# Ones on TensorE before the memory lands, the second weight unit by rows of 128, and one small load on another queue

### What does this kernel compute?

```python
def rmsnorm(x, g):
    y = x * lax.rsqrt(jnp.mean(x * x, axis=-1, keepdims=True) + RMS_EPS)
    return y * g

def mem_cross_attention(h, mem_n, w_q, w_kv, w_o):
    q = (h @ w_q).reshape(B, S, X_HEADS, X_HEAD_DIM)
    k, v = jnp.split(mem_n @ w_kv, 2, axis=-1)      # w_kv: 2048 x 1024 per layer
    ...

for i in range(DEPTH):                               # DEPTH = 2
    h = h + mixer[i](rmsnorm(h, norm_mix[i]))        # swa_sink_attention, diff_attention
    mem_n = rmsnorm(mem, norm_mem[i])
    h = h + mem_cross_attention(rmsnorm(h, norm_cross[i]), mem_n, x_w_q[i], x_w_kv[i], x_w_o[i])
    h = h + conv_ffn(rmsnorm(h, norm_ffn[i]), ...)
return rmsnorm(h, norm_final)
```

### What does the change do?

TensorE waits for the tile of ones and multiplies it by itself 12 times into a part of PSUM that the kernel overwrites later, ahead of its first wait for a load, and 9 times more behind the transposes of the first memory quarter. The second weight unit and the second quarter are split and multiplied in four pieces of 128 rows, as the first were; the transposes of quarters three and four follow units one and two as before. The load of the norm weights of the memory is issued on ScalarE's queue as its second load and no longer on SyncE's queue as its first.

```diff
--- before.py
+++ after.py
@@ -432,9 +432,6 @@
             def by_rows(w):
                 return w.rearrange("(k p) n -> p k n", p=P)
 
-            sp.dma_start(stage[0:32, 0:P], norm_mem.rearrange("l (c f) -> (l c) f", f=P))\
-                .then_inc(mem_gain_landed, 16)
-
             def load_tokens(dst, src, cg, landed):
                 sp.dma_start(dst[cg], src[0, :, 512 * cg:512 * cg + 512].rearrange("(b p) n -> p b n", p=P))\
                     .then_inc(landed[cg], 16)
@@ -556,6 +553,12 @@
 
         @block.tensor
         def _(pe):
+            def keep_busy(n):
+                for i in range(n):
+                    pe.matmul(PD[:, 0:P], ones[:], ones[:], start=True, stop=True)
+
+            pe.wait_ge(ones_ready, 1)
+            keep_busy(12)
             pe.wait_ge(ident_landed, 16)
 
             pe.wait_ge(mem_gain_landed, 16)
@@ -581,28 +584,28 @@
               ins.then_inc(tables_turned, 1)
 
             turn_tokens(mem_tokens, mem_landed, 0, PC)
-            pe.wait_ge(ones_ready, 1)
-
-            for k in range(4):
-                if k < 3:
-                    pe.wait_ge(first_x_lo, k + 1)
-                    pe.wait_ge(first_lo, k + 1)
-                else:
-                    pe.wait_ge(x_lo, 1)
-                    pe.wait_ge(lo_ready, 1)
-                for m in range(4):
-                    w = slice(m * P, (m + 1) * P)
-                    ins = triple(pe, PA[:, m * SEQ:(m + 1) * SEQ], whi[:, 0, k, w], wlo[:, 0, k, w],
-                                 xhi[:, k], xlo[:, k], start=m % 2 == 0 and k == 0, stop=False)
-                if k == 3:
-                    ins.then_inc(units_used, 1)
-                if k == 0:
-                    turn_tokens(mem_tokens, mem_landed, 1, PD)
+            keep_busy(9)
+
+            for u in range(2):
+                for k in range(4):
+                    pe.wait_ge(first_x_lo if k < 3 else x_lo, 3 * u + k + 1 if k < 3 else u + 1)
+                    pe.wait_ge(first_lo if k < 3 else lo_ready, 3 * u + k + 1 if k < 3 else u + 1)
+                    for m in range(4):
+                        w = slice(m * P, (m + 1) * P)
+                        ins = triple(pe, PA[:, m * SEQ:(m + 1) * SEQ], whi[:, u, k, w], wlo[:, u, k, w],
+                                     xhi[:, 4 * u + k], xlo[:, 4 * u + k],
+                                     start=m % 2 == 0 and u == 0 and k == 0, stop=False)
+                    if k == 3:
+                        ins.then_inc(units_used, 1)
+                    if u == 0 and k == 0:
+                        turn_tokens(mem_tokens, mem_landed, 1, PD)
+                pe.wait_ge(mem_copied, u + 1)
+                turn_tokens(mem_tokens, mem_landed, u + 2, pair[2 + u])
             for l in range(DEPTH):
                 if l == 1:
                     pe.wait_ge(mem_kv, 1)
                 for kq in range(KQ):
-                    if l == 1 or kq > 0:
+                    if l == 1 or kq > 1:
                         pe.wait_ge(x_lo, 4 * X_MEM[l] + kq + 1)
                         proj_unit(pe, B_MEM + 2 * l, kq, PA, xhi, xlo, kq, kq == 0, kq == 3)\
                             .then_inc(units_used, 1)
@@ -610,9 +613,6 @@
                         pe.wait_ge(gains_landed, 48)
                         pe.wait_ge(mem_copied, 3)
                         pe.transpose(PC[:, 0:P], stage[:, 0:P], ident[:]).then_inc(gains_turned, 1)
-                    if l == 0 and kq < 2:
-                        pe.wait_ge(mem_copied, kq + 1)
-                        turn_tokens(mem_tokens, mem_landed, kq + 2, pair[2 + kq])
                     if l == 1 and kq == 0:
                         pe.wait_ge(x_copied, 2)
                         turn_tokens(x_tokens, x_landed, 2, PD)
@@ -1124,6 +1124,8 @@
         @block.scalar
         def _(act):
             act.dma_start(ident[:], const_ident).then_inc(ident_landed, 16)
+            act.dma_start(stage[0:32, 0:P], norm_mem.rearrange("l (c f) -> (l c) f", f=P))\
+                .then_inc(mem_gain_landed, 16)
             for n, a in ((1, norm_cross), (2, norm_mix), (3, norm_ffn)):
                 act.dma_start(stage[32 * n:32 * n + 32, 0:P], a.rearrange("l (c f) -> (l c) f", f=P))\
                     .then_inc(gains_landed, 16)
@@ -1131,14 +1133,16 @@
             act.activation(warm[:, 0, 0:1], ones[:, 0:1], ACT.Copy)
 
             act.wait_ge(gains_copied, 1)
-            for k in range(4):
-                act.wait_ge(first_copied if k < 3 else mem_copied, k + 1 if k < 3 else 1)
-                act.activation(xhi[:, k], memT[:, k], ACT.Copy, scale=gain(G_MEM[0] + k))\
-                   .then_inc(first_x_hi if k < 3 else x_hi, 1)
-                if k == 0:
-                    act.wait_ge(raw_landed[0], 16)
-                act.activation(whi[:, 0, k], raw[:, 0, k], ACT.Copy).then_inc(first_hi if k < 3 else hi_ready, 1)
-            for cg in range(1, 4):
+            for u in range(2):
+                for k in range(4):
+                    c = 4 * u + k
+                    act.wait_ge(first_copied if k < 3 else mem_copied, 3 * u + k + 1 if k < 3 else u + 1)
+                    act.activation(xhi[:, c], memT[:, c], ACT.Copy, scale=gain(G_MEM[0] + c))\
+                       .then_inc(first_x_hi if k < 3 else x_hi, 1)
+                    if k == 0:
+                        act.wait_ge(raw_landed[u], 16)
+                    act.activation(whi[:, u, k], raw[:, u, k], ACT.Copy).then_inc(first_hi if k < 3 else hi_ready, 1)
+            for cg in range(2, 4):
                 hi_unit(act, 0, cg)
                 act.wait_ge(mem_copied, cg + 1)
                 x_hi_quarter(act, memT, G_MEM[0], cg)
@@ -1535,22 +1539,22 @@
                 dve.tensor_copy(memT[:, 4 * cg:4 * cg + 4].rearrange("p c t -> p (c t)"), pair[2 + cg % 2][:])\
                    .then_inc(mem_copied, 1)
 
-            dve.wait_ge(turned, 1)
-            for k in range(4):
-                dve.tensor_copy(memT[:, k], PC[:, k * SEQ:(k + 1) * SEQ])\
-                   .then_inc(first_copied if k < 3 else mem_copied, 1)
-            dve.wait_ge(gains_copied, 1)
-            for k in range(4):
-                dve.wait_ge(first_x_hi if k < 3 else x_hi, k + 1 if k < 3 else 1)
-                dve.scalar_tensor_tensor(out=xlo[:, k], in0=memT[:, k], scalar=gain(G_MEM[0] + k),
-                                         in1=xhi[:, k].bitcast(F32), op0=ALU.mult, op1=ALU.subtract)\
-                   .then_inc(first_x_lo if k < 3 else x_lo, 1)
-                dve.wait_ge(first_hi if k < 3 else hi_ready, k + 1 if k < 3 else 1)
-                dve.tensor_tensor(wlo[:, 0, k], raw[:, 0, k], whi[:, 0, k].bitcast(F32), ALU.subtract)\
-                   .then_inc(first_lo if k < 3 else lo_ready, 1)
-            lo_unit(dve, 0, 1)
-            copy_mem(1)
-            x_lo_quarter(dve, X_MEM[0], memT, G_MEM[0], 1)
+            for u in range(2):
+                dve.wait_ge(turned, u + 1)
+                for k in range(4):
+                    dve.tensor_copy(memT[:, 4 * u + k], pair[2 + u][:, k * SEQ:(k + 1) * SEQ])\
+                       .then_inc(first_copied if k < 3 else mem_copied, 1)
+                if u == 0:
+                    dve.wait_ge(gains_copied, 1)
+                for k in range(4):
+                    c = 4 * u + k
+                    dve.wait_ge(first_x_hi if k < 3 else x_hi, 3 * u + k + 1 if k < 3 else u + 1)
+                    dve.scalar_tensor_tensor(out=xlo[:, c], in0=memT[:, c], scalar=gain(G_MEM[0] + c),
+                                             in1=xhi[:, c].bitcast(F32), op0=ALU.mult, op1=ALU.subtract)\
+                       .then_inc(first_x_lo if k < 3 else x_lo, 1)
+                    dve.wait_ge(first_hi if k < 3 else hi_ready, 3 * u + k + 1 if k < 3 else u + 1)
+                    dve.tensor_tensor(wlo[:, u, k], raw[:, u, k], whi[:, u, k].bitcast(F32), ALU.subtract)\
+                       .then_inc(first_lo if k < 3 else lo_ready, 1)
             for cg in (2, 3):
                 lo_unit(dve, 0, cg)
                 copy_mem(cg)
```

### Where does the old version spend its time?

The page is one execution under the profiler, slowest core; times in us unless marked ns, Lnnn a source line. Parts: engine busy times, 40 slices in busy tenths (PEclk is TensorE's granted clock), DMA queues, the critical chain, the costliest instruction groups (busy, mean ns, idle before and its releaser), DMA issues.

```text
span 2375.1 us, 36027 instructions
## 1 busy us (share of the span) xinstructions
PE 2339.3 (98%) x14782; PEld 2086.9 (88%) x14782; DVE 1737.1 (73%) x1956; ACT 1184.9 (50%) x1368; POOL 8.5 (0%) x19
## 2 busy tenths in 40 slices
PE   8999999999999999999999999999999999999998
PEld 7999989888888888888999999889888888888887
DVE  7767667877777777777966766887767676666667
ACT  6645456644444444444544444556544444444444
POOL 1000000000000000000000000000000000000000
PEclk9999999999999999999999999999999999999999
DMA  8544434555555555555464654445555555555552
GB/s 302 194 160 144 142 124 142 199 191 185 195 186 188 195 183 193 189 184 193 161 199 137 196 163 157 159 142 178 191 183 193 194 178 194 193 188 183 194 191 93
DMA packets 213533, 424.99 MB, mean 179 GB/s; under 512 B 6944, under 2 KB 7232, under 8 KB 213312
## 3 DMA queue, kind: packets, MB, share of 16 engines
q1 hardware_dynamic: 212464, 421.57, 53.3%
q0 software_dynamic: 688, 1.97, 0.3%
q10 hardware_dynamic: 288, 0.11, 0.0%
HBM read 421.53 MB, written 2.10 MB: 178 GB/s over the span
## 4 chain that ended last, share of the span: by engine, by line
PE 93%; DVE 4%; ACT 1%; DMA 0%; issue 0%; SPq 0%; ACTq 0%; DVEq 0%
PE pair L370 34%; PE pair L372 17%; PE pair L341 13%; PE pair L343 13%; PE pair L342 13%; DVE wlo L258 1%; PE pair L691 0%; DMA raw<-in_x_w_kv 0%; ACT whi L250 0%; DVE h L408 0%; PE pair L680 0%; DVE pbuf L1670 0%; PE pair L670 0%; PE pair L667 0%; PE pair L1018 0%
## 5 line engine op out<-in xcount | busy, mean ns | idle before, releaser
L258 DVE TENSOR_TENSOR wlo<-raw,whi 128x2048 fp32r<-128x2048 f32 x395 | 902.9, 2288 | 344.3 <-ACT whi L250 343.5
L250 ACT ACTIVATE whi<-raw 128x2048 fp32r<-128x2048 f32 x395 | 755.0, 1914 | 671.1 <-PE pair L372 404.0
L370 PE MATMUL pair<-xx,whi 128*128 128x512 f32 x2880 | 1001.6, 393 | 1.2
L372 PE MATMUL pair<-xx,wlo 128*128 128x256 f32 x2880 | 801.4, 278 | 0.0
L370 PEld LDWEIGHTS pair<-xx,whi 128*128 128x128 f32 x2880 | 539.5, 187 | 127.5 <-issue 5.2
L372 PEld LDWEIGHTS pair<-xx,wlo 128*128 128x128 f32 x2880 | 542.2, 188 | 0.1
L341 PE MATMUL pair<-xx,whi 128*128 128x256 f32 x1184 | 341.9, 289 | 6.7 <-DVE wlo L1549 2.6
L343 PE MATMUL pair<-xx,wlo 128*128 128x256 f32 x1184 | 335.5, 283 | 0.0
L342 PE MATMUL pair<-xx,whi 128*128 128x256 f32 x1184 | 335.4, 283 | 0.0
L341 PEld LDWEIGHTS pair<-xx,whi 128*128 128x128 f32 x1184 | 227.4, 192 | 14.2 <-issue 9.4
L342 PEld LDWEIGHTS pair<-xx,whi 128*128 128x128 f32 x1184 | 227.5, 192 | 1.2 <-issue 1.0
(11 more groups left out here) (215 smaller groups left out, 2617.3 us busy)
## 6 DMA issues: line engine op xcount, KB each, us to landing
raw<-in_ffn_w_up SPq DMA_DIRECT2D x176, 1024.0 KB, 5.0
raw<-in_ffn_w_down SPq DMA_DIRECT2D x88, 1024.0 KB, 5.0
raw<-in_diff_w_qkv SPq DMA_DIRECT2D x48, 1024.0 KB, 5.1
raw<-in_swa_w_qkv SPq DMA_DIRECT2D x20, 1024.0 KB, 5.1
raw<-in_x_w_kv SPq DMA_DIRECT2D x16, 1024.0 KB, 7.6
raw<-in_swa_w_o SPq DMA_DIRECT2D x16, 1024.0 KB, 5.0
raw<-in_diff_w_o SPq DMA_DIRECT2D x16, 1024.0 KB, 5.1
raw<-in_x_w_q SPq DMA_DIRECT2D x8, 1024.0 KB, 5.3
```

The lines of the kernel that those rows point to most:

```text
L250: act.activation(whi[:, s], raw[:, s], ACT.Copy).then_inc(hi_ready, 1)
L258: dve.tensor_tensor(wlo[:, s], raw[:, s], whi[:, s].bitcast(F32), ALU.subtract)\
L370: pe.matmul(banks[m], whi[:, s, k, w], act2[:, c].rearrange("p a t -> p (a t)"), start=c == 0, stop=False, skip_group_check=True)
L372: ins = pe.matmul(banks[m][:, 0:SEQ], wlo[:, s, k, w], act2[:, c, 0], start=False, stop=last and k == 3, skip_group_check=True)
```

### What were the times without the change?

| | |
|---|---|
| time, median of 3 | 2378.32 us (2377.74 to 2379.59) |
| the profiled execution | 2376.9 us, span 2375.1 us |
| TensorE busy | 2339.3 us (98%) |
| VectorE busy | 1737.1 us (73%) |
| ScalarE busy | 1184.9 us (50%) |
| chain that ended last | TensorE 93%, VectorE 4%, ScalarE 1% |
| TensorE busy from 0 to 10 us | 2.28 us |
| TensorE busy from 10 to 15, 15 to 20, 20 to 25 us | 3.86, 5.00, 3.29 us |
| DMA engines' busy share from 0 to 10, 10 to 35 us | 0.77, 1.05 to 1.06 |

### What was expected?

The prediction took a serial chain through ScalarE and VectorE to bound the kernel's start; 3.0 us from the chain and 0.2 us from the rest gave 2378.3 - 3.2 = 2375.1 us, range 2371.8 to 2378.4 us.

### Did it help?

New time over old: 0.9988, so close to no change.

The changed kernel takes 2374.98 us (median of 22, 2373.34 to 2376.21) where the kernel before takes 2377.57 us (median of 22, 2376.20 to 2379.59): a ratio of 0.9988, 95% interval 0.9983 to 0.9994, so 0.12% faster. The forecast was 2375.1 us.

A forecast was written before the change was run, and what follows sets the result against it.

The forecast's parts named there:

- The bound: Start of the kernel: a serial chain through ScalarE and VectorE, 7.0 us a turn from 15.33 us, not TensorE alone.
- The size: Third unit: low part at 19.3 us instead of 22.35 us; TensorE there near 24.9 us, chain ready near 26.2 us.
- The split between the parts: Start of the kernel: 3.0 us gained from the chain by splitting the second unit by rows, 0.2 us from the rest.
- the second unit by rows: Second weight unit and memory quarter in row groups: the third unit's split starts at 19.3 us, 3.0 us gained.
- all the rest: Ones on TensorE and earlier issue of the first load: 0.2 us together, since most of the ones' saving ends in a wait.
- the first unit frees VectorE near 13.2 us, copies of the second quarter follow at once: VectorE after the first unit: second-quarter copies without delay, first weight piece near 14.0 us, four groups ended near 17.4 us.
- Pace by rows: ScalarE in the second unit: 0.92 us a row group for memory and weight together, four groups ended near 17.4 us.
- The load on the other queue: Start of the kernel: the earlier issue of the first load may bring 0.3 us more.
- Carrying to the end: After 36.30 us TensorE has no idle time to about 150 us, so the chain's gain should carry to the end.

### Why was the prediction right, and which of its steps was wrong?

**The bound.** The forecast said that the start is set by a chain through ScalarE and VectorE: a unit's high part, its low part, the copy of a memory quarter, its high part, 7.0 us a turn, and that TensorE only waits for it. That held. With the change the turn is still 7.0 us (19.23 to 26.23 us), TensorE still waits 1.43 and 0.88 us, and putting VectorE's copy ahead of its low part removed both waits and brought the fourth unit from 33.17 to 30.49 us.

**The size.** For the whole change it was forecast that the low part of the third unit would start at 19.3 us instead of 22.35 us; it starts at 19.23 us. TensorE was forecast to be free for the third unit at 24.9 us and to wait until 26.2 us; it was free at 24.74 us and started at 26.17 us. The fourth unit's products start 3.13 us sooner, against a forecast gain of 3.2 us, and the median moved by 2.6 us, from 2377.57 to 2374.98 us (ratio 0.9988, 0.9983 to 0.9994).

**Luck in the number.** The forecast of 2375.1 us lies closer to the 2374.98 us measured than its terms do. It took 3.2 us off 2378.3 us, a median of three executions; the median of 22 is 2377.57 us, 0.7 us lower, and the medians differ by 0.6 us less than forecast. The two errors cancel.

**The split between the parts was wrong.** The forecast gave 3.0 us to the second unit by rows and 0.2 us to all the rest, arguing that most of what the ones (the multiplications of ones that keep TensorE busy) save on TensorE ends in a wait. With everything but the ones the fourth unit started at 36.01 us, 0.29 us sooner than before, and the time was 0.9998 of the time before (0.9989 to 1.0007); with the ones alone it started at 36.81 us, 0.51 us later than before, and the time was 1.0001 (0.9991 to 1.0010). In the traces neither part brings more than about 0.5 us without the other; the intervals of the times alone would leave room for 2 to 3 us. The step that failed is "the first unit frees VectorE near 13.2 us, copies of the second quarter follow at once": a copy also needs its transposes, and TensorE runs those behind the first 12 products. Without the ones these products start at 11.34 us and take 2.70 us, the eight transposes behind them take 1.91 us, and VectorE waits 1.80 us and copies from 15.98 us. With the ones they start at 10.39 us, and the two take 1.51 and 1.04 us, and VectorE copies from 13.15 us without a wait. In the kernel before VectorE was free of the first unit only at 13.99 us, so 13.2 us already held the shorter first transposes that the ones give, and the 3.0 us put down to the rows contained the gain of the ones.

**The main cause, stated outright.** The change is faster because the second memory quarter reaches VectorE at 13.15 us, just when VectorE is done with the first unit, and because the second unit is then split in pieces beside it; the third unit's low part starts at 19.23 us instead of 22.35 us. That this goes through the copies and not through faster products was shown without any ones: with the eight transposes moved ahead of the first 12 products, at the slow 1.97 us and with products that came no sooner (11.47 us), the copies started at 13.99 us and not at 15.98 us, and the fourth unit at 34.01 us, 2.00 us sooner than in the same kernel without the move (0.13 us of it from an earlier landing). The ones also shorten the first transposes (1.97 to 1.11 us), which is the remaining 0.84 us.

**Pace by rows.** A piece of memory and one of weight took ScalarE 0.92 us, four groups from 13.61 to 17.3 us, as forecast. By the Trainium skill's page "ScalarE: Activation LUTs", section "What ACT_TABLE_LOAD costs", an activation with immediate scale and bias takes 186 ns plus 0.833 ns an element, 93 ns more for each operand of one value a partition, and neighbours overlap by 93 ns. The trace agrees: 0.61 us for 512 elements, 0.49 to 0.51 us for 256 with the gain as such an operand.

**The load on the other queue.** The forecast gave it up to 0.3 us. Without the norm weights ahead of it the first memory quarter was issued at 0.75 us and landed 4.8 us later, at 5.6 us, instead of at 6.5 us (issued at 1.21 us, landed 5.3 us later). The first transposes did not gain from that: they start at 6.68 us, and at 6.58 us before. TensorE turns the gains ahead of the memory, and the norm weights now landed 5.1 us after their issue at 1.22 us instead of 1.6 us, so TensorE could turn them at 6.47 us and not at 2.62 us; the ones run to 6.49 us besides. With everything but the ones TensorE waited for the norm weights until 6.57 us. What is left of the gain is at the first weight unit, which landed at 8.5 us. With the ones alone, in the old order, it landed at 9.1 us, ScalarE waited 0.30 us for it, and the last low piece of the first unit started at 12.80 us instead of 12.55 us. That is about 0.25 us for the queue, an estimate from two traces; the whole change without this move was not run.

**Carrying to the end.** The forecast let the gain stand from 36 us to the end. It stood to 310 us (3.13 us). After that the profiled execution lost 1.5 us in one stretch, 314 to 317 us, in which TensorE ran at 1.2 GHz, and the remaining 1.64 us stood to the end (the last step of the chain starts at 2368.03 us and at 2369.67 us before). The stretch was seen in the profiles of four of the seven kernels, with ones and without, but not in the profile of before. Whether the change makes it more frequent was not settled: 16 of 22 times of the changed kernel lie in the upper of its two groups, and 11 of 22 before. That share, and not the start of the kernel, is the likely reason why the medians differ by 2.6 us and not by 3.1 us.

### What carries over to other kernels?

When pieces are made smaller to start a consumer earlier, follow each of its inputs to its own producer: here the split by rows paid 0.3 us until the transposes on the other engine came in time, and 2.3 us (36.30 to 34.01 us) once a change of order had them come in time, with no warm-up multiplications at all. Follow a moved load in the same way: the first memory quarter landed about 1 us sooner, and TensorE, which first turns what was moved to the other queue, had nothing of it. A part of a change that is worth next to nothing alone can still be needed, so measure the whole, and the whole without each part. Where two engines work in a fixed turn, put the step that the other engine needs first: two exchanged lines on VectorE brought the fourth unit 2.68 us forward, of which 1.54 us were left at 310 us.

### What did the runs show of the hardware?

- At the start of the kernel before, the granted clock of the profile reads 1.00, but products of 256 columns start 0.21 us apart (11.71 to 11.92 us), as they do in the changed kernel at 315 us where it reads 0.50 (314.68 to 314.89 us); at the other level they start 0.12 us apart (10.58 to 10.70 us in the changed kernel). At the start, the distance of the products is what tells the level of 1.2 GHz, not the column of the clock. The Trainium skill's page "TensorE: Matmul & The Clock Gate", section "Part 1: The HAM clock gate", says that an idle TensorE is at 1.2 GHz by default and that activity releases the throttle; this case's distances agree.
- Ones from 1.0 us on had the first real transposes at the higher level (1.11 us against 1.97 us). A wait of 3.71 us behind them brought the lower level back (granted clock 0.59 and then 0.50), while the wait of 1.71 us at the same place in the kernel before did not.
- A stage that none of the edits touches, near 314 to 321 us, ran for about 3 us at 0.50 in the profiled executions of four kernels and at 1.00 throughout in those of the other three, behind idle time of like length; it costs 1.5 us (20.20 us against 18.71 us between the same two low parts). A gain of 3 us in 2377 us has to be read from one place in the trace, since the end of the kernel carries this too.
- Two small loads that were issued beside the first large ones landed late: 64 KB after 4.3 us and 16 KB after 5.1 us, against 1.8 and 1.6 us where the first large load was issued 0.46 us later, behind the 16 KB.
